# A front of four feed-forward tiles and layer-norm sums finished on VectorE, in a two-layer hybrid encoder step

## The diff under test

The front into a feed-forward phase works on four tiles: half 0 of tiles 0 and 1, then half 0 of tiles 2 and 3 in four banks of `msc`, then half 1 of all four, tile by tile. Chunks 2 and 3 are cast sooner, and tiles 2 and 3 take their low-weight products last. The front into a mixer keeps two tiles; in half 1 all products with xh come ahead of those with xl. The sums and square sums take in their last tile on VectorE, so that two products with ones are left per half. The unrounded x of half 1 is written by ScalarE (tiles 0 to 3 ahead of a feed-forward phase, all eight ahead of a mixer), and VectorE writes tiles 4 to 7 after its last scaling.

```diff
         def pe_ln_sums(pe, ph, s):
-            pe.wait_ge(sum_ready.sem, sum_ready.at(L, 6 + 3 * s))
-            pe.matmul(mean_bank(s), ones, zsum[:, in_half(s)], start=True, stop=False)
...
-            pe.matmul(mean_bank(s), ones, x[:, KT - 1, in_half(s)], start=False, stop=True)\
-              .then_inc(mean_mm.sem, mean_mm.by)
-            pe.matmul(rstd_bank(s), ones, zsqs[:, in_half(s)], start=True, stop=False)
-            pe.wait_ge(sq_ready.sem, sq_ready.at(L, 7 + 4 * s))
-            pe.matmul(rstd_bank(s), ones, last_sq[:, in_half(s)], start=False, stop=True)\
-              .then_inc(stat_mm.sem, stat_mm.by)
+            L = LN_OF[ph]
+            pe.wait_ge(sum_ready.sem, sum_ready.at(L, 7 + 4 * s))
+            pe.matmul(mean_bank(s), ones, zsum[:, in_half(s)], start=True, stop=True).then_inc(mean_mm.sem, mean_mm.by)
+            pe.wait_ge(sqs_ready.sem, sqs_ready.at(L, 7 + 4 * s))
+            pe.matmul(rstd_bank(s), ones, zsqs[:, in_half(s)], start=True, stop=True).then_inc(stat_mm.sem, stat_mm.by)
...
         # act_tail: the order on ScalarE
-            square(1, 1)
             full(0, 0)
+            square(1, 1)
             full(0, 1)
             hi(0, 3)
             full(0, 2)
+            square(1, 2)
             hi(0, 4)
-            square(1, 2)
+            square(1, 3)
+            hi(0, 5)
+            if more:
+                cast_chunk(act, T0 + KT + 2, T0 + 7)
             full(0, 3)
-            hi(0, 5)
-            square(1, 3)
             full(0, 4)
             mean_square(1)
-            full(0, 5)
             hi(0, 6)
             hi(0, 7)
+            full(0, 5)
             root(1)
...
-            cast_chunk(act, T0 + KT + 2, T0 + 7)
-            for k in range(KT):
-                hi(1, k)
-                if k == 3:
-                    cast_chunk(act, T0 + KT + 3, T0 + 7)
+            cast_chunk(act, T0 + KT + 3, T0 + 7)
+            if to_ffn:
+                act.activation(small[:, 57:58], ones[:, 0:1], ACT.Silu)
+                for k in range(KT):
+                    hi(1, k)
+                    if k < KT // 2:
+                        full(1, k)
+                return
+            for ks in (range(KT // 2), range(KT // 2, KT)):
+                for k in ks:
+                    hi(1, k)
+                for k in ks:
+                    full(1, k)
...
         # dve_tail
-            for j in range(3):
+            for j in range(4):
                 take(0, j)
                 add_z(0, j)
                 add_square(0, j)
-            take(0, 3)
...
             by_rstd(1, 0)
             by_rstd(1, 1)
-            full(0)
-            full(1)
             by_rstd(1, 2)
-            full(2)
-            full(3)
             less_mean(1, 3)
             by_rstd(1, 3)
-            full(4)
-            full(5)
             less_mean(1, 4)
             by_rstd(1, 4)
-            full(6)
-            full(7)
+            if to_ffn:
+                for k in range(KT // 2, KT):
+                    full(k)
...
         # pool_ln, c is the first chunk of the next phase
             pool_chunk(pool, c + 2)
-            lo(1, range(KT // 2))
+            if c in in_front:
+                pool_chunk(pool, c + 3)
+                lo(1, range(KT))
+                return
+            lo(1, range(KT))
             pool_chunk(pool, c + 3)
-            lo(1, range(KT // 2, KT))
...
         # pe_front
+            def half_tile(j, s, lag):
+                for k in range(KT + lag):
+                    if k < KT:
+                        hi_products(j, s, k)
+                    if k >= lag:
+                        mm = lo_product(j, s, k - lag)
+                return mm
+            def late_weight_tile(j, s):
+                pe.wait_ge(hi_ready.sem, hi_ready.at(b + j))
+                for k in range(KT):
+                    pe.matmul(bank(j, s), hi_slot(b + j)[:, k, :], xh[:, k, in_half(s)], start=k == 0, stop=False)
+                    pe.matmul(bank(j, s), hi_slot(b + j)[:, k, :], xl[:, k, in_half(s)], start=False, stop=False)
+                pe.wait_ge(lo_ready.sem, lo_ready.at(b + j))
+                for k in range(KT):
+                    pe.matmul(bank(j, s), lo_slot(b + j)[:, k, :], xh[:, k, in_half(s)], start=False, stop=k == KT - 1)
...
+            for k in range(KT + 2):
+                for j in range(2):
+                    if k < KT:
+                        hi_products(j, 0, k)
+                if k == 4:
+                    pe_ln_sums(pe, prev, 1)
+                for j in range(2):
+                    if k >= 2:
+                        lo_product(j, 0, k - 2)
+            if b in in_front:
+                for j in (2, 3):
+                    pe.wait_ge(normed.sem, normed.at(L, len(LN_K) - 1))
+                    late_weight_tile(j, 0)
+                free(1)
+                for j in range(4):
+                    if j == 2:
+                        pe.wait_ge(normed.sem, normed.at(L, 2 * len(LN_K) - 1))
+                    half_tile(j, 1, 1).then_inc(tile_done.sem, tile_done.by)
+            else:
+                free(1)
+                for j in range(2):
+                    for k in range(KT):
+                        hi_products(j, 1, k)
+                for j in range(2):
+                    for k in range(KT):
+                        mm = lo_product(j, 1, k)
+                    mm.then_inc(tile_done.sem, tile_done.by)
```

More of the change, by code:

```diff
@@ L240, in lo_slot, with tile_slot @@
             return spare[c][1] if c in spare else by_k(wl[:, c % 2, :])
+        in_front = {base[ph] + j: j for ph in PLAN[1:] if ph[0] == "ffn" for j in range(4)}
+        def tile_slot(T, par):
+            if isinstance(T, int) and in_front.get(T, 0) >= 2:
+                return msc[:].rearrange("p (s r) n -> p r s n", r=2)[:, par, :, 0:HALF]
+            return slot(par)
         def pe_tile(pe, T, par, kts, rh, rl, before=None, k0=0):
             if T >= 2:
-                pe.wait_ge(evacuated[par].sem, evacuated[par].at(half(T) - 1))
+                pe.wait_ge(evacuated[par].sem, evacuated[par].at(half(T) - (2 if T - 2 in in_front else 1)))
             pe.wait_ge(lo_ready.sem, lo_ready.at(T))
@@ L331, in up @@
                         return pe_first_pair(pe, "ffn", occ)
+                    if tile(b_up, 2, i, 0) in in_front:
+                        return
                     for par in range(2):
@@ L357, in up @@
                         act.wait_ge(evacuated[1].sem, evacuated[1].at(half(T) - 1))
-                    act.activation(halves(gate), slot(0), ACT.Silu).then_inc(evacuated[0].sem, evacuated[0].by)
+                    act.activation(halves(gate), tile_slot(T, 0), ACT.Silu).then_inc(evacuated[0].sem, evacuated[0].by)
                     act_split(act, tile(b_up, 2, i, 1), 1)
@@ L377, in up @@
                         dve.wait_ge(hid_lo.sem, hid_lo.at(f0 + i - 1))
-                    dve.tensor_tensor(halves(hid), halves(gate), slot(1), ALU.mult)\
+                    dve.tensor_tensor(halves(hid), halves(gate), tile_slot(T, 1), ALU.mult)\
                        .then_inc(evacuated[1].sem, 1)
@@ L384, in up @@
                        .then_inc(hid_lo.sem, 1)
-                loop(dve, n, up, peel=1 if occ == 0 and g == 0 else 0)
+                loop(dve, n, up, peel=0 if g else 2 if occ else 1)
                 if g < len(GROUPS) - 1:
@@ L389, in dve_ffn @@
                     dve_tail(dve, ("ffn", occ), 1.0)
-        zsum, zsqs, last_sq = view(2 * TOK, TOK), view(3 * TOK, TOK), view(4 * TOK, TOK)
+        zsum, zsqs = view(2 * TOK, TOK), view(3 * TOK, TOK)
         spread = view(5 * TOK, 2, HALF)
@@ L400, in build @@
         tail_evac = Signal("tail_first_half_evacuated", per=4)
-        sum_ready = Signal("z_sum_ready", per=10)
-        sqs_ready = Signal("z_square_sum_ready", per=10)
+        sum_ready = Signal("z_sum_ready", per=12)
+        sqs_ready = Signal("z_square_sum_ready", per=12)
         sq_ready = Signal("z_square_ready", per=12)
@@ L414, in build @@
         xl_ready = Signal("x_lo_ready", per=2 * KT)
-        x_ready = [Signal("x_first_half_ready", per=KT), Signal("x_second_half_ready", per=KT)]
+        QT = KT // 2
+        x_ready = {(h, g): Signal(f"x_half_{h}_tiles_{g * QT}_ready", per=QT) for h in range(2) for g in range(2)}
         def in_half(s):
@@ L464, in pe_ln_sums @@
         def pe_ln_sums(pe, ph, s):
-            L, T0 = LN_OF[ph], tail_start(ph)
-            pe.wait_ge(sum_ready.sem, sum_ready.at(L, 6 + 3 * s))
-            pe.matmul(mean_bank(s), ones, zsum[:, in_half(s)], start=True, stop=False)
[L469 to L473, removed]
-            pe.matmul(mean_bank(s), ones, x[:, KT - 1, in_half(s)], start=False, stop=True)\
-              .then_inc(mean_mm.sem, mean_mm.by)
-            pe.matmul(rstd_bank(s), ones, zsqs[:, in_half(s)], start=True, stop=False)
-            pe.wait_ge(sq_ready.sem, sq_ready.at(L, 7 + 4 * s))
```

(60 more changed lines are left out.)

## The computation

```python
for i in range(DEPTH):
    x = layer_norm(a*x + 0.5*swiglu_ffn(x, ffn1_w_gu[i], ffn1_w_d[i]), ln_g[i,0], ln_b[i,0])
    y = gla_mixer(x, ...) if i % 2 == 0 else gdn_mixer(x, ...)
    x = layer_norm(a*x + y, ln_g[i,1], ln_b[i,1])
    x = layer_norm(a*x + 0.5*swiglu_ffn(x, ffn2_w_gu[i], ffn2_w_d[i]), ln_g[i,2], ln_b[i,2])

def layer_norm(x, g, b):                     # over the width of 1024
    mu = mean(x); var = mean((x - mu)**2)
    return (x - mu) * rsqrt(var + 1e-5) * g + b
def swiglu_ffn(x, w_gu, w_d):                # 1024 -> 2 x 2816 -> 1024
    gate, up = split(x @ w_gu)
    return (silu(gate) * up) @ w_d
```

## Where the time went without the edit

| | before |
| --- | --- |
| median of 3 runs | 3135.43 us (3134.74 to 3136.14) |
| profiled execution: time | 3133.99 us |
| profiled execution: span | 3132.2 us |
| granted TensorE clock, mean | 0.987 |
| PE busy | 3006.7 us (96%) |
| PE weight load busy | 2873.4 us (92%) |
| VectorE busy | 1298.4 us (41%) |
| ScalarE busy | 970.5 us (31%) |
| GpSimd busy | 996.7 us (32%) |
| chain that ended last | PE 81%, DVE 11%, issue 4%, ACT 3% |

### One profiled run, no edit

One profiled execution on the slowest core, in us unless ns is written; L12 is line 12 of the kernel. 1 busy time (PEld: TensorE's weight loads), 2 busy tenths in 40 slices (PEclk: granted clock), 3 DMA queues, 4 the chain that ended last, 5 costly groups with the idle time before them and its releaser, 6 DMA issues.

```text
span 3132.2 us, 61217 instructions
## 1 busy us (share of the span) xinstructions
PE 3006.7 (96%) x25598; PEld 2873.4 (92%) x25598; DVE 1298.4 (41%) x2011; ACT 970.5 (31%) x1821; POOL 996.7 (32%) x452
## 2 busy tenths in 40 slices
PE   8999998999999999999999989999999979999998
PEld 8999997887899999999999988888988868999997
DVE  3222234334621213622222567777277756212135
ACT  2111126333411111411111355454355444111113
POOL 3333333221533333533333421111211105333332
PEclk9999999999999999999999999999999989999999
DMA  3222221222112222212222211211121112122222
GB/s 135 75 74 81 77 86 55 82 77 78 68 68 75 74 81 76 79 65 77 75 82 74 81 42 64 71 64 65 67 71 64 67 36 80 68 74 74 82 74 87
DMA packets 63472, 230.61 MB, mean 74 GB/s; under 512 B 8385, under 2 KB 12353, under 8 KB 59906
## 3 DMA queue, kind: packets, MB, share of 16 engines
q1 hardware_dynamic: 58050, 200.27, 18.3%
q10 hardware_dynamic: 5184, 26.74, 2.4%
HBM read 209.76 MB, written 17.22 MB: 72 GB/s over the span
## 4 chain that ended last, share of the span: by engine, by line
PE 81%; DVE 11%; issue 4%; ACT 3%; POOL 0%; DVEq 0%; ACTq 0%; POOLq 0%
PE gem L253 57%; PE gem L762 10%; PE gem L457 4%; DVE work L626 1%; PE msc L747 1%; PE msc L1440 1%; DVE work L1861 1%; DVE work L1763 1%; DVE msc L643 1%; DVE work L649 1%; PE msc L1432 1%; PE msc L971 1%; DVE work L1964 1%; PE msc L979 1%; PE msc L1527 1%
## 5 line engine op out<-in xcount | busy, mean ns | idle before, releaser
L309 POOL TENSOR_TENSOR wl<-raw,wh 128x1024 fp32r<-128x1024 f32 x312 | 783.0, 2510 | 1898.3 <-ACT wh L281 1876.1
L281 ACT CAST wh<-raw 128x1024 fp32r<-128x1024 f32 x302 | 317.1, 1050 | 1366.8 <-PE gem L253 1347.7
L253 PE MATMUL gem<-xh,wh 128*128 128x320 f32 x2592 | 590.6, 309 | 0.3 <-POOL wl L309 0.3
L253 PE MATMUL gem<-xh,wl 128*128 128x320 f32 x2592 | 590.7, 309 | 0.0
L253 PE MATMUL gem<-xl,wh 128*128 128x320 f32 x2592 | 590.4, 309 | 0.0
L253 PEld LDWEIGHTS gem<-xh,wh 128*128 128x128 f32 x2592 | 433.4, 188 | 0.5 <-issue 0.5
L253 PEld LDWEIGHTS gem<-xl,wh 128*128 128x128 f32 x2592 | 433.3, 188 | 0.0
L253 PEld LDWEIGHTS gem<-xh,wl 128*128 128x128 f32 x2592 | 433.1, 188 | 0.0
L378 DVE TENSOR_TENSOR work<-work,gem 128x640 f32<-128x640 f32 x88 | 72.3, 821 | 869.5 <-PE gem L253 846.7
L762 PE MATMUL gem<-xh,wh 128*128 128x320 f32 x1056 | 270.8, 338 | 9.4 <-DVE xh L2071 9.4
L253 PE MATMUL gem<-hh,wh 128*128 128x320 f32 x1216 | 277.1, 309 | 1.8 <-DVE hl L1210 1.8
(11 more groups left out here) (311 smaller groups left out, 4138.6 us busy)
## 6 DMA issues: line engine op xcount, KB each, us to landing
raw<-wstream SPq DMA_DIRECT2D x368, 512.0 KB, 3.5
work<-gdn_s ACTq DMA_DIRECT2D x8, 1024.0 KB, 4.9
gdn_s_out<-work ACTq DMA_DIRECT2D x8, 1024.0 KB, 5.5
work<-gla_s ACTq DMA_DIRECT2D x4, 1024.0 KB, 6.3
gla_s_out<-work ACTq DMA_DIRECT2D x4, 1024.0 KB, 3.9
x<-x_in SPq DMA_DIRECT2D x2, 1280.0 KB, 8.1
y_out<-x SPq DMA_DIRECT2D x16, 160.0 KB, 1.8
gdn_p_out<-work ACTq DMA_DIRECT2D x8, 128.0 KB, 5.9
```

The lines of the kernel that those rows point to most:

```text
L253: mm = pe.matmul(gem[:, par, s, 0:HALF], w, r[:, k, s * HALF:(s + 1) * HALF], start=(k == 0 and n == 0), stop=(k == kts - 1 and n == 2))
L281: act.copy(wh[:, par, :], raw[:, par, :]).then_inc(hi_ready.sem, hi_ready.by)
L309: pool.tensor_tensor(wl[:, par, :], raw[:, par, :], wh[:, par, :].bitcast(F32), ALU.subtract)\
```

## Measured

The edit saved 0.74% of the run time.

| | before | after |
| --- | --- | --- |
| median | 3135.78 us (3134.74 to 3142.54, 4 runs) | 3117.19 us (3116.24 to 3123.54, 4 runs) |
| ratio to before | | 0.9926 (95% interval 0.9906 to 0.9947) |
| profiled execution: span | 3132.2 us | 3114.7 us |
| granted TensorE clock, mean | 0.987 | 0.987 |
| PE busy | 3006.7 us | 2997.3 us |

The medians differ by 18.6 us, or 0.59%. The ratio in the table is not that of these medians; it puts the gain at 0.74%, and its interval, 0.5 to 0.9%, holds both. In the changed kernel the front's products are lines 818 (xh), 822 (xl) and 836 to 840 (tiles 2 and 3, half 0); the pairs' products are line 261, `hi` is 523, `full` is 528 on ScalarE and 665 on VectorE, and GpSimd's subtraction is 724.

The account below looks back on a forecast made before the run. TensorE was taken to bound nearly the whole span, starving at five fronts. 7 us at each of three feed-forward fronts, 3 at each of two mixer fronts and 1 net for sums make 28 us: 3107 us, 8 in 10 between 3090 and 3123.

Parts of the forecast that it names:

- 7 us gained at each of three feed-forward fronts: Fronts into feed-forward phases: 48 products of tiles 2 and 3 fill TensorE's gap, 7 us gained at each of three.
- Both parts that the forecast named: Feed-forward fronts: 48 products, 7 us, done meanwhile; unrounded writes out of VectorE's chain, last xh 2 to 3 us sooner.
- a cast ahead of the mean's square: In the norm at the fronts: an extra chunk cast there gives about 1 us back.
- After a wait the pace is 0.27 us a product, and 4 to 5 us a front are lost to that: TensorE after waits for xh: 0.27 us a product against 0.147 later, over some 40 products, 4 to 5 us a front.
- Unrounded writes in VectorE's chain stand waiting and delay the last xh: VectorE between its scalings, half 1: one write waited 2.35 us, took 0.43; removing them brings last xh 2 to 3 us sooner.
- xl stays late, so that tile 0 of half 1 should stall 2 to 4 us: Half 1 of the front: four unrounded writes follow the last scaling, GpSimd's subtractions take 0.90 us each; stall 2 to 4 us.
- 3 us at each of two mixer fronts: Fronts into the two mixers: 3 us gained at each.
- The products with ones, 1 us net: Norm's sums: 24 fewer products of 0.54 us are 13 us, but longer VectorE sums and fronts' waits leave 1 us net.
- The other side, near 3150 us: Longer sums delay mean and variance 2 us at each of twelve halves, xl later, stalls stay; near 3150 us; slower given 0.04.

## Review

### Why the prediction was right in direction and too high in size

Forecast were 3107 us, 28 us faster, with a range of 3090 to 3123; measured were 3117.2 us, 18.6 us faster. The main cause of the gain is that TensorE has 48 more products to do (half 0 of tiles 2 and 3 of the next feed-forward phase, 7 us at 0.147 us) while VectorE and ScalarE still norm half 1. With the four-tile front switched off and all else kept, the kernel took 3133.8 us, and the three fronts into feed-forward phases were 6.0 to 6.3 us longer each. The 28 us were 21 for these fronts, 6 for those into the two mixers and 1 for the norm's sums. The profiles have 23.6 gained at the feed-forward fronts, 3.3 lost in the two mixer phases, 1.5 lost in the last norm, and 1.25 at the start, in code that was not changed.

**7 us gained at each of three feed-forward fronts.** Right: 7.8, 8.3 and 7.5 us, 23.6 instead of 21. Both parts that the forecast named work, but not alike. Set against before, the fronts gain 15.1 us if only the four tiles are kept and VectorE's writes are put back into its chain (241.0 to 225.9 us), 5.2 us if the writes stay moved and the four tiles are taken away (to 235.8), and 23.6 with both (to 217.5). So 3.3 us come only together: the shorter chain pays where TensorE has work to bridge what is left of it. All three kernels have the earlier casts and the new sums, too, which the kernel before has not: the old sums put back changed these fronts by 0.6 us in all, and the casts were never undone alone. That each front came out near 7 is in part luck: a stall of 2 to 4 us was expected in half 1 and was 0.4 us, and about 1 us was allowed for a cast ahead of the mean's square, while half 0 now waits 2.3 us where it waited for nothing.

**After a wait the pace is 0.27 us a product, and 4 to 5 us a front are lost to that.** Borne out. In the gap of before TensorE did 49 products in 18 us at a mean granted clock of 0.72, that is with part of it at 1.2 GHz after waits of 2.0 and 3.3 us; after the change the same part of the front is granted 1.00, 2.4 GHz throughout, and no wait in it is over 0.75 us. The Trainium skill's page "TensorE: Matmul & The Clock Gate", section "HAM oscillation — how this bites in real kernels", tells of products that run cold because TensorE was left waiting between them; these rows agree, 0.27 against 0.147 us a product.

**Unrounded writes in VectorE's chain stand waiting and delay the last xh.** Right, and the trace shows beside what they stood. GpSimd's subtraction of a whole chunk began at 1328.51 and took 2.37 us; VectorE's second write of a pair finished only after it, at 1331.4:

```profile
1328.51 2.37 POOL L709 TENSOR_TENSOR hl<-raw,hh 128x1024 fp32r<-128x1024 f32 x1
```

```profile
1328.60 2.82 DVE L657 TENSOR_SCALAR x<-work,lnc 128x320 f32<-128x320 f32 x2
```

The Trainium skill's page "SBUF — State Buffer", section "SBUF: two separate sides", says of the ports that VectorE and GpSimd share that "the shared pair is an exclusive lock, not a bandwidth split", for a VectorE operation that uses both of its port pairs or has two inputs in SBUF; a write of 0.43 us that stands until a subtraction of 2.37 us has ended agrees with it. Whether these writes use both port pairs no run here shows.

**xl stays late, so that tile 0 of half 1 should stall 2 to 4 us.** Wrong. It stalled 0.41 us in the second front into a feed-forward phase. TensorE came to it late enough, and the other waits for xl there, 1.9 us in four pieces of 0.27 to 0.75 us, sit in half 0 of tiles 0 and 1, where the granted clock stayed at 1.00.

**3 us at each of two mixer fronts.** This is the term that failed: 6 us were forecast, and these two phases together lost 3.3 us in the profiles (linear attention 1.05 faster, gated delta net 4.4 slower). The front into the gated delta net reached the block of x products behind it only 0.8 us sooner. Two things stand in the place of this term.

First, the writes left VectorE's chain but came to stand ahead of xh on ScalarE. VectorE did end its last scaling 3.7 us sooner (39.3 us after the tail's first addition, against 43.0), and it had tiles 4 and 5 scaled at 1791.0. ScalarE, however, wrote the unrounded tiles 0 to 3 before it rounded tile 4, from 1792.73 on:

```profile
1790.18 0.82 DVE L657 TENSOR_TENSOR work<-work,msc 128x640 f32<-128x640 f32 x1
```

```profile
1790.55 2.27 ACT L528 ACTIVATE x<-work,lnc 128x320 f32<-128x320 f32 x4
1792.73 2.27 ACT L523 ACTIVATE xh<-work,lnc 128x320 fp32r<-128x320 f32 x4
```

```profile
1793.42 0.64 PE L818 MATMUL gem<-xh,wh 128*128 128x320 f32 x1 [1.82 <-ACT xh L523]
```

TensorE, which has no products of tiles 2 and 3 to do here, still waited 1.10 and 1.82 us for xh in half 1 (0.73 and 1.82 in the other mixer's front), besides 1.9 us for xl in half 0, where it had waited for none. From 1789 to 1802 us the granted clock was 0.62, and most products took 0.27 us. That ScalarE's order makes this wait is read from these rows; no run changed that order.

Second, the forecast counted when the front ends and didn't ask which of its two output tiles is finished first, and who waits for that one. With all products with xl last, both tiles finish together. Before, ScalarE emptied tile 0 2.7 us before the block of x products began; now it does so 1.1 us before. VectorE's first convolution starts later against TensorE, and TensorE waits 1.91 us for its output instead of 0.29. With only the order of before put back the wait was 0.17 us. Over the first 90-odd us of the phase, up to the same step of VectorE (line 1843 of the kernel before), the five profiles with the new order have 93.2 to 95.7 us and the three with the old one 90.7 to 92.4, so about 3 us of the 4.4 go with the order and with the lower clock behind its wait. The remainder is scatter: the rest of that phase took 748.8 to 759.3 us in kernels that share its code. In time the order could not be told apart: with it alone put back the median was 3117.4 us, with runs from 3111 to 3124.

**The products with ones, 1 us net.** Not borne out, though it is too small to settle in the time. 24 products of 0.54 us fell away, and the last norm became 1.5 us longer; TensorE waits 3.0 us there instead of 0.7, for sums that now end with one more addition each on VectorE. With the old sums put back alone the last norm got back 0.8 of the 1.5 us, the three feed-forward fronts became 0.6 us longer in all, and the kernel took 3114.7 us, within the uncertainty of the changed kernel. So the products saved gained nothing that can be measured.

**The other side, near 3150 us.** Its sum was not given and does not come out: 2 us at each of twelve halves are 24 us, which makes 3159, or 3146 with the 13 us of saved products taken off. Little of it came: the longer sums cost 0.8 us where nothing hides them, and the xl of half 1 0.4 us in the second front into a feed-forward phase.

With both side changes undone (old sums, old order into the mixers) the kernel took 3111.8 us against 3117.3 for the changed kernel on the same chip, and the fronts kept 23.1 of 23.6 us. So the gain does not come from the side changes. Whether they cost the 5.5 us between these two is not settled: the intervals (0.9900 to 0.9933 and 0.9922 to 0.9963) overlap, and the runs without the side changes were granted a mean clock of 0.988 to 0.991, the others 0.981 to 0.987. Also open is why the kernel with the writes put back into the chain took 3131.4 us where its fronts explain 3125.7; in its profile the gated-delta phase, with the same code, is longer by the rest. Its three runs with a clock of 0.986 or 0.987 took 3126.3 to 3128.3 us, so the excess goes with a lower clock, whose cause is not shown.

### What to carry to other kernels

Where an engine starves at a seam, look first for work behind the seam that needs only what is already there: 48 products brought forward gained 15.1 us over three fronts, a chain with its writes moved elsewhere 5.2 us alone, and with the products the clock stayed up besides. A write that is taken out of one engine's chain costs again where it stands ahead of the awaited result on another: in a mixer's front four of them held ScalarE's next xh back by 1.7 us. When products are put in another order, ask which output is finished first and who waits for that one, not only when the last is done. The 24 products taken from TensorE where it mostly waits anyway gained nothing measurable here, and the additions that replace them lengthen the chain that it waits for.

### Not expected of the hardware

Six waits of 0.27 to 0.75 us in the second front into a feed-forward phase left the granted clock at 1.00, where waits of 2.0 and 3.3 us before brought the stretch to 0.72. And the granted clock of the gated-delta phase, with its many small products, sags at other places from one execution to the next (0.78 in 25 us of one profile, 1.00 at about the same work of another). Behind its first 90-odd us, with the same code in all eight profiles, this phase took from 748.8 us at a mean granted clock of 0.98 to 759.3 us at 0.97, while the three feed-forward fronts of the changed kernel repeated to 0.04 us.
